# Hybrid decoder layer on eight cores: the mixer tile rebuilt around a folded gate, a later LayerNorm 1, token-major attention and centred values

## The chip, the cores and the metric

The kernel runs on the eight cores of one Trainium2 chip. Every core executes the same program on its own share of the batch: one prompt sequence of 4096 tokens and 16 of the 128 sample tokens. The cores don't exchange data. The metric is the device time in microseconds (us) of the slowest core.

## What is computed

One decoder layer, for a prompt group and a sample group, cut to what matters here (D = 1024, feed-forward width 2816, alpha = 2 ** 0.25):

```
shift, scale, gate = split(silu(c) @ w_ada + b_ada)          # once per sequence
z = (x * (1 + scale) + shift) @ w_in                         # 2816 columns
q, k, v, rq, rk, rv, rg = split(z)                           # 8 query heads, 2 key/value heads, 4 retention heads
att = softmax over a band of 128 keys and a learned sink     # rotary on 16 of 64 dims
ret = silu(rg) * group_norm(retention(rotary(rq), rotary(rk), rv)) * gn_w
x = LN1(alpha * x + (1 + gate) * (concat(att, ret) @ w_out))
x = LN2(alpha * x + (1 + gate2) * swiglu(x * (1 + scale2) + shift2))
```

Retention runs in chunks of 128 tokens and carries a 128 by 128 state per head. The sample group is one token per sequence and reads a key/value cache and a stored state.

## The kernel before, in words

The program has three stages, with a barrier between them at which every engine waits for all engines and all transfers. The **mixer stage** takes the prompt in 32 tiles of 128 tokens. The **sample stage** does the mixer of the sample tokens and computes the modulation vectors of the feed-forward layer. The **FFN stage** takes the prompt in eight groups of 512 tokens and then the 16 sample tokens.

Nobody writes the order of the instructions by hand. Each operation is recorded with the tiles that it reads and writes (`Prog.op`, L99; `Prog.dma`, L105). `_schedule` (L148) simulates the engines with estimated durations (`_est_ns`, L49) and picks, per engine, the operation that can start first; a tie goes to the lower priority number. `emit` (L206) writes each engine's list in that order, with semaphore waits. On the chip every engine and DMA queue works its list strictly in that order, so a wait holds up all that stands behind it. PSUM banks count as written by whoever reads them.

A mixer tile has three parts, which run one step apart from each other (loop at L726): `front(t)`, `back1(t-1)`, `back2(t-2)`.

`front` (L561) loads the tile transposed, by eight DMA transposes on SyncE's queue (`xT_load`, L563), scales it with the modulation (L573 on VectorE, L576 on ScalarE) and multiplies it with `w_in` in six column chunks (L583). The attention queries and keys get their rotary turn on VectorE (L556 to L559), the retention queries and keys by two products from PSUM (L598, L599) and two sums (L600, L602). ScalarE forms the sigmoid of the gate by three activations (L608 to L610). TensorE transposes queries and keys (L623 to L629); VectorE and ScalarE copy the results out (L631 is a VectorE copy of 128x1024).

`back1` (L633) forms attention scores by group and key block (L644), their exponentials (L646) and masks (L647), the weighted values (L653) and the row sums by a second set of matmuls with ones (L655), both with 512 columns and channel-major output, so that the division (L657 to L661) works on 128x512. Then comes retention: scores, output, the state update (L676) and its bf16 copy (L679), and the group norm with mean and variance (`gn_tail`, L684; sums at L690 and L692, the normalisation at L701, the gate at L703).

`back2` (L705) transposes the retention output, multiplies with `w_out` (L712, L713), applies the gate (L715), adds the residual (L716) and does LayerNorm 1 (`ln_tail`, L530: two ScalarE passes with sums at L533 and L534, a third at L541, two VectorE passes over 128x1024 at L542 and L543). The result is stored in f32 (`y1d`); after every fourth tile GpSimd's queue copies it to bf16 (`y1b`).

In the sample stage `ada` (L435) streams twelve chunks of modulation weights on GpSimd's queue through two slots and accumulates in the PSUM bank `pA`. The sample's state products (L825) accumulate in another bank, `pO`. State updates (L835, L836), state stores and the second half of the state loads follow, then the attention over the cache, whose values come by `s_ckt<-cv`.

In the FFN stage `ffn_group` (L941) loads each group of `y1b` by eight DMA transposes, scales it, runs 22 chunks of up and gate matmuls (L966, L968) with weights from a ring of four buffers, the activation (L970 to L974), and for each of four tiles the down matmuls (L980) with the gate, the residual and LayerNorm 2 (`ln2_tail`, L924). The hidden activations have two buffers.

## Time and profile before

| what | us |
|---|---|
| three timed runs: median (lowest to highest) | 2098.48 (2095.93 to 2102.63) |
| span of the profiled execution (core 0, the slowest) | 2104.8 |
| shortest span among its cores (core 7) | 2089.0 |
| TensorE matmul busy | 1659.9 (79%) |
| VectorE busy | 1149.5 (55%) |
| ScalarE busy | 1051.4 (50%) |
| GpSimd busy | 82.0 (4%) |

The profile gives one execution, on its slowest core. Its time is its span, 2104.8 us; no other time of that execution is known, and the three timed runs are other executions. Busy shares are means over stages that have different limits, so the views by stage, below, say more than this table. The granted clock is that of TensorE, where 1.00 is 2.4 GHz and 0.50 is 1.2 GHz. Ends of matmuls are modelled, so the distance between starts tells more than a duration.

### The profile page before, as it was taken

What the parts mean: (1) busy time and instruction counts of PE and PEld (TensorE: products, weight loads), DVE (VectorE), ACT (ScalarE), POOL (GpSimd) and SP (SyncE); (2) the same over time, 40 slices, a digit from 0 to 9 for tenths busy, and PEclk for the clock granted to TensorE, in tenths of its full rate; (3) what the DMA queues carried; (4) which work ended last, traced back from release to release, by engine and by line L of the source; (5) the groups of instructions that cost most, each with busy time, mean ns of one, the idle gap of its engine ahead of it and who ended that gap; (6) DMA issues with size and microseconds to landing.
All of it is one profiled execution on the core that took longest, in us unless ns stands there. A gap on an engine that the chain in (4) does not pass through costs nothing.

```text
span 2104.8 us, 30824 instructions; the slowest of 8 cores (2089.0 to 2104.8 us)
## 1 busy us (share of the span) xinstructions
PE 1659.9 (79%) x8819; PEld 805.3 (38%) x8968; DVE 1149.5 (55%) x2503; ACT 1051.4 (50%) x2122; POOL 82.0 (4%) x106
## 2 busy tenths in 40 slices
PE   0247888888888888274358999999999999999973
PEld 0123444434444343053323444444444444444432
DVE  0036999999999998342123443444535454535342
ACT  0025777777777776310134454453536454545432
POOL 3000010201100000011000000000000000000000
PEclk9978999999999999675568999999999999999985
DMA  9991349799897252298865445453536353544424
GB/s 160 151 140 40 101 96 151 101 146 149 151 146 124 75 127 66 69 179 134 157 147 153 133 152 141 128 168 110 177 94 190 101 174 117 160 130 132 159 82 160
DMA packets 230758, 277.35 MB, mean 132 GB/s; under 512 B 130000, under 2 KB 178432, under 8 KB 230048
## 3 DMA queue, kind: packets, MB, share of 16 engines
q1 hardware_dynamic: 148912, 220.84, 37.2%
q0 software_dynamic: 81680, 54.53, 24.9%
q8 instruction: 75, 1.23, 0.2%
q14 instruction: 91, 0.75, 0.1%
HBM read 274.83 MB, written 68.62 MB: 163 GB/s over the span
## 4 chain that ended last, share of the span: by engine, by line
PE 56%; DVE 12%; issue 11%; DMA 8%; ACT 7%; SPq 4%; another core or an unknown queue 1%; DVEq 0%; ACTq 0%; POOL 0%; POOLq 0%
PE pZ L980 15%; PE pS L966 13%; PE pO L968 6%; PE pK L968 6%; DMA s_xt<-wam 4%; PE pZ L712 3%; PE pZ L713 3%; PE pT L583 2%; SPq L116 2%; PE pZ L583 2%; SPq L119 2%; DMA s_wring<-wus 1%; PE pK L655 1%; DVE s_st L692 1%
## 5 line engine op out<-in xcount | busy, mean ns | idle before, releaser
L966 PE MATMUL pS<-s_h2T,s_wring 128*128 128x512 bf16 (+1 forms) x1556 | 342.4, 360 | 60.7 <-DMA s_wring<-wus 22.4
L980 PE MATMUL pZ<-s_win,s_hidT 128*128 128x512 bf16 (+1 forms) x1424 | 316.8, 382 | 5.2 <-DVE s_hidT L974 3.5
L973 DVE TENSOR_TENSOR s_sgt<-pS,s_sgt 128x512 f32<-128x512 f32 (+1 forms) x198 | 125.3, 633 | 336.6 <-ACT s_sgt L972 335.6
L583 PE MATMUL pZ<-s_win,s_hT 128*128 128x512 bf16 x993 | 241.4, 387 | 55.1 <-ACT s_st L697 30.6
L970 ACT ACTIVATE s_sgt<-pS 128x512 f32<-128x512 f32 (+1 forms) x198 | 108.6, 549 | 273.3 <-PE pS L966 263.5
L966 PEld LDWEIGHTS pS<-s_h2T,s_wring 128*128 128x128 bf16 x1584 | 144.0, 99 | 232.3 <-issue 71.8
L980 PEld LDWEIGHTS pZ<-s_win,s_hidT 128*128 128x128 bf16 (+1 forms) x1452 | 142.3, 98 | 178.1 <-issue 9.1
L968 PE MATMUL pO<-s_h2T,s_wring 128*128 128x512 bf16 (+1 forms) x777 | 171.3, 360 | 1.8 <-DVE s_sgt L973 0.9
L968 PE MATMUL pK<-s_h2T,s_wring 128*128 128x512 bf16 (+1 forms) x778 | 169.1, 356 | 0.7
L583 PEld LDWEIGHTS pZ<-s_win,s_hT 128*128 128x128 bf16 x1024 | 96.1, 99 | 181.8 <-issue 86.6
L972 ACT ACTIVATE s_sgt<-s_sgt 128x512 f32<-128x512 f32 (+1 forms) x198 | 115.4, 583 | 17.8 <-ACT s_sgt L971 0.7
L971 ACT ACTIVATE s_sgt<-s_sgt 128x512 f32<-128x512 f32 (+1 forms) x198 | 115.2, 582 | 16.8 <-ACT s_sgt L970 1.1
L927 ACT ACTIVATE s_jk<-s_rr 128x1024 bf16<-128x1024 f32 (+1 forms) x33 | 34.8, 1055 | 167.7 <-DVE s_rr L988 153.2
L583 PE MATMUL pT<-s_win,s_hT 128*128 128x256 bf16 (+1 forms) x512 | 96.7, 333 | 22.0 <-DVE s_tB L599 12.7
L968 PEld LDWEIGHTS pO<-s_h2T,s_wring 128*128 128x128 bf16 x792 | 72.9, 100 | 87.1 <-issue 6.3
L968 PEld LDWEIGHTS pK<-s_h2T,s_wring 128*128 128x128 bf16 x792 | 72.1, 99 | 83.1
L576 ACT ACTIVATE s_hT<-s_xTb,s_mT,s_sc 128x128 bf16<-128x128 bf16 x128 | 62.8, 491 | 69.5 <-DVE s_hT L573 69.1
L987 DVE TENSOR_TENSOR s_tm<-pZ,s_g 128x512 f32<-128x512 f32 x64 | 44.2, 690 | 86.5 <-PE pZ L980 86.3
L646 ACT ACTIVATE s_pex<-pS 128x512 bf16<-128x512 f32 x126 | 70.8, 588 | 26.6 <-PE pS L644 26.5
L712 PE MATMUL pZ<-s_WoA,s_attT 128*128 128x512 bf16 x253 | 66.8, 387 | 14.8 <-ACT s_retT L710 14.3
L583 PEld LDWEIGHTS pT<-s_win,s_hT 128*128 128x128 bf16 x512 | 46.5, 98 | 67.4 <-issue 42.9
L974 DVE TENSOR_TENSOR s_hidT<-pK,s_sgt 128x512 bf16<-128x512 f32 (+1 forms) x99 | 62.8, 634 | 9.8
(301 smaller groups left out, 2384.1 us busy)
## 6 DMA issues: line engine op xcount, KB each, us to landing
s_wring<-wus SPq DMA_DIRECT2D x198, 512.0 KB, 3.6
s_tab<-tabs SPq DMA_DIRECT2D x32, 512.0 KB, 7.9
s_xt<-xp SPq DMA_DIRECT2D x32, 512.0 KB, 6.3
y1d<-s_y SPq DMA_DIRECT2D x32, 512.0 KB, 7.0
s_yB<-y1d SPq DMA_DIRECT2D x32, 512.0 KB, 4.8
yp<-s_yo SPq DMA_DIRECT2D x32, 512.0 KB, 5.1
wus<-w_up POOLq DMA_DIRECT2D x44, 256.0 KB, 44.8
xbd<-xp POOLq DMA_DIRECT2D x8, 1024.0 KB, 29.8
```

Of the source, the lines that this page charges most:

```text
L576: P.op('act', lambda e, kc=kc: e.activation(out=hT[s2][:, kc, :], in_=xTb[s2][:, kc, :], func=AF.Identity, scale=sc1[:, kc, 0:1], bias=mT1 ...
L583: P.op('pe', [lambda e, kc=kc, pz=pz, n0=n0, nw=nw: e.matmul(pz[:, 0:nw], lhsT=hT[s2][:, kc, :], rhs=win[:, kc, n0:n0 + nw], start=(kc == ...
L646: P.op('act', lambda e, ps_=ps_, pe_=pe_: e.activation(out=pe_[:], in_=ps_[:], func=AF.Exp, scale=0.125), reads=[('pS', idx % 2)], writes= ...
L712: P.op('pe', [lambda e, hg=hg, nn=nn: e.matmul(pZ[nn][:], lhsT=attT[s2][:, hg, :], rhs=WoA[:, hg, nn * 512:(nn + 1) * 512], start=(hg == 0 ...
L713: [lambda e, h=h, nn=nn: e.matmul(pZ[nn][:], lhsT=retT[:, h, :], rhs=WoR[:, h, nn * 512:(nn + 1) * 512], start=False, stop=(h == 3)) for h ...
L966: P.op('pe', [lambda e, kc=kc, w=w, bi=bi: e.matmul(pG[bi][:, 0:ntok], lhsT=wring[w][:, kc, 0:128], rhs=h2T[hs][:, kc, 0:ntok], start=(kc ...
L968: P.op('pe', [lambda e, kc=kc, w=w, bi=bi: e.matmul(pU[bi][:, 0:ntok], lhsT=wring[w][:, kc, 128:256], rhs=h2T[hs][:, kc, 0:ntok], start=(k ...
L970: P.op('act', lambda e, bi=bi: e.activation(out=sgt[bi][:, 0:ntok], in_=pG[bi][:, 0:ntok], func=AF.Exp, scale=-1.0), reads=[('pG', bi)], w ...
L971: P.op('act', lambda e, bi=bi: e.activation(out=sgt[bi][:, 0:ntok], in_=sgt[bi][:, 0:ntok], func=AF.Ln, bias=1.0, scale=1.0), reads=[('sgt ...
L972: P.op('act', lambda e, bi=bi: e.activation(out=sgt[bi][:, 0:ntok], in_=sgt[bi][:, 0:ntok], func=AF.Exp, scale=-1.0), reads=[('sgt', bi)], ...
L973: P.op('dve', lambda e, bi=bi: e.tensor_tensor(out=sgt[bi][:, 0:ntok], in0=pG[bi][:, 0:ntok], in1=sgt[bi][:, 0:ntok], op=ALU.mult), reads= ...
L980: P.op('pe', [lambda e, c=c, nn=nn, j=j, mp=mp: e.matmul(pZ[nn][0:mp, :], lhsT=hidT[hs][:, c, j * 128:j * 128 + mp], rhs=wdn[:, c, nn * 51 ...
```

## The change

- **Folded gate.** `w_out` is multiplied once, at the start, by the gate (divided by alpha) and the group norm weights, from f32 rows that SyncE's queue loads. `back2` then only adds the residual to each PSUM half and stores the sum (`r1d`, f32). The sample stage loads `w_out` again, unfolded, on GpSimd's queue.
- **LayerNorm 1 in the FFN stage.** `ln1_group` loads four tiles of `r1d`, takes statistics with `bn_stats`, normalises once on ScalarE into bf16, which one DMA transpose per tile (SBUF to SBUF) turns, and once on VectorE into f32; weight and bias are applied on GpSimd. `h2T` then gets weight, bias and modulation in one VectorE pass. `y1b` is gone. LayerNorm 2 uses `bn_stats` too, and adds its bias on GpSimd.
- **Token-major attention.** The exponentials' block is the stationary operand and 65 columns move (64 values and a column of ones, which gives the row sum), so sums come with the values and the division works on 128x8 and 128x256. Scores of both key blocks go through one activation and one mask of 128x1024, in place.
- **Centred values.** The mean over each head is taken out of `w_in`'s value columns at the start (four mean columns are added to the last chunk, which restore the state outputs). The group norm then needs no mean: one square, one sum, and a product of PSUM, scale and gate.
- **The input** is transposed for four tiles at a time (`x_group`).
- **Moved work.** GpSimd does the rotary turn of attention and the bf16 copy of the state. ScalarE copies the transposed retention queries and keys. The sums of the retention rotary turn stay on VectorE, as before. The gate's sigmoid is multiplied straight from PSUM.
- **Banks and buffers.** `front` and `back2` share three PSUM banks `pZ`; `pO` and `pK` are gone, and the sample stage uses `pA` and `pB` in their place, `pA` for `ada` as well. The hidden activations have one buffer.
- **The planner** gets new estimates of durations and issue times, and other earliest times for the loads on GpSimd's queue.

The diff, cut to the lines that these points rest on:

```diff
+                tot += w * max(56.0, n / 2.4 + 3.0)
...
+                    tot += 185.0 + 0.833 * fd + 95.0 * nap + (190.0 if k.get('accum_out') is not None else 0.0)
...
+                    tot += 150.0 + fd * (2.2 if name == 'tensor_tensor' else 1.0)
...
+    SYNC_LAT = 200.0
...
+            issue_ns = 1300.0 * len(pairs)
...
+        pZ = [gst.enter_context(nc.psum_tensor("pZ%d" % i, [128, 512], F32)) for i in range(3)]
+        pS = gst.enter_context(nc.psum_tensor("pS", [128, 1024], F32))
+        pA = gst.enter_context(nc.psum_tensor("pA", [128, 512], F32))
+        pB = gst.enter_context(nc.psum_tensor("pB", [128, 512], F32))
...
+                    P.op('pe', [lambda e, j=j, jj=jj, kc=kc, wt=wt: e.matmul(pA[:, j * 17:(j + 1) * 17], lhsT=wt[:, kc, jj * 128:(jj + 1) * 128], rhs=scT[:, kc, :], start=(kc == 0), stop=(kc == 7))
+                                for kc in range(8)], reads=[wkey, 'scT'], writes=['pA'])
...
+                    P.op('dve', lambda e: e.tensor_reduce(out=wm, in_=wv, axis=AX.X, op=ALU.add), reads=[('win', 3)], writes=['mtmp'])
...
+                    P.op('dve', lambda e: e.tensor_copy(out=win[:, :, DFF:DIN], in_=wm), reads=['mtmp'], writes=[('win', 5)])
...
+                        P.op('dve', lambda e, kc=kc: e.tensor_tensor(out=wv[:, kc], in0=wv[:, kc], in1=wm[:, kc, :].unsqueeze(2).to_broadcast([128, 4, 128]), op=ALU.subtract),
...
+                        P.dma('sp', (xt[xi][:], w_out[kc * 128:(kc + 1) * 128, :]), writes=[('xt', xi)], semkey='xt%d' % xi)
...
+                            P.op('dve', lambda e, kc=kc, xi=xi: e.tensor_tensor(out=Wo[:, kc, :], in0=xt[xi][:], in1=g1[:], op=ALU.mult), reads=[('xt', xi), 'g1'], writes=['Wo'])
...
+                def x_group(gi):
+                    P.dma('sp', [(hTg[s][:, kc, :], xbd[gi * 512:(gi + 1) * 512, kc * 128:(kc + 1) * 128]) for kc in range(8)],
...
                 def front(t):
...
+                    if t % 4 == 1 and t + 3 < NT:
+                        x_group(t // 4 + 1)
...
+                        P.op('pe', [lambda e, kc=kc, pz=pz, n0=n0, nw=nw: e.matmul(pz[:, 0:nw], lhsT=hTg[hs][:, kc, (t % 4) * 128:(t % 4 + 1) * 128], rhs=win[:, kc, n0:n0 + nw], start=(kc == 0), stop=(kc == 7))
...
+                            P.op('act', lambda e, pz=pz, et=et: e.activation(out=et[:], in_=pz[:], func=AF.Exp, scale=-1.0), reads=[zkey], writes=[('etmp', s2)])
...
+                            P.op('dve', lambda e, pz=pz, et=et: e.tensor_tensor(out=sg[s3][:], in0=pz[:], in1=et[:], op=ALU.mult), reads=[zkey, ('etmp', s2)], writes=[('sg', s3)])
...
+                    P.op('pool', lambda e: e.tensor_tensor(out=tav, in0=rv_, in1=cb, op=ALU.mult), reads=[('rst', s2), 'ropeA'], writes=['ta'])
...
+                    P.op('act', lambda e: e.activation(out=rqkT[s3][:].rearrange("p a b -> p (a b)"), in_=pTb[:], func=AF.Copy), reads=['pT'], writes=[('rqkT', s3)])
...
+                    P.op('dve', lambda e: e.tensor_copy(out=qkT[s3][:].rearrange("p a b -> p (a b)"), in_=pTb[:, 0:640]), reads=['pT'], writes=[('qkT', s3)])
...
                 def back1(t):
...
+                        P.op('act', lambda e, pt=pt: e.activation(out=pt.rearrange("p a b c -> p (a b c)"), in_=pS[:, b0 * 512:1024], func=AF.Exp, scale=0.125),
...
+                        P.op('dve', lambda e, pt=pt: e.tensor_tensor(out=pt, in0=pt, in1=m2[:, b0:2, :].unsqueeze(2).to_broadcast([128, 2 - b0, 4, 128]), op=ALU.mult),
...
+                        P.op('pe', [lambda e, b=b, ks=ks, g=g, h=h: e.matmul(pAB[g][:, h * 65:(h + 1) * 65], lhsT=PT[g][:, b, h, :], rhs=Vx[ks][:, g, 0:65], start=(b == b0), stop=(b == 1))
...
+                    P.op('dve', lambda e: e.reciprocal(out=rdn[:], in_=dn[:]), reads=['dn'], writes=['rdn'])
...
+                        P.op('pool', lambda e: e.tensor_tensor(out=Sb[:], in0=S[:, :, 0:128], in1=Gt[:].rearrange("p (a b) -> p a b", a=4), op=ALU.mult), reads=['S', 'Gt'], writes=['Sb'])
...
+                    P.op('act', lambda e: e.activation(out=oq[:], in_=pA[:], func=AF.Square), reads=['pA'], writes=[oqk])
...
+                        P.op('dve', lambda e, h=h: e.scalar_tensor_tensor(out=ar[s2][:, 512 + h * 128:512 + (h + 1) * 128], in0=pA[:, h * 128:(h + 1) * 128], scalar=st4[:, 8 + h:9 + h],
...
                 def back2(t):
...
+                        P.op('dve', lambda e, pz=pz, xv=xv: e.tensor_tensor(out=xv, in0=pz[:], in1=xv, op=ALU.add), reads=[zkey, ('xt', s3)], writes=[('xt', s3)])
+                    P.dma('sp', (r1d[t * 128:(t + 1) * 128, :], xt[s3][:]), reads=[('xt', s3)], writes=[('r1d', t)], semkey='r1o%d' % s3)
...
+                P.dma('pool', [(WoA[0:64, :, :], wo_att[0]), (WoA[64:128, :, :], wo_att[1]),
...
+                            fns.append(lambda e, h=h, b=b: e.matmul(pA[0:NB, h * 128:(h + 1) * 128], lhsT=ZQ[:, h, b * NB:(b + 1) * NB], rhs=Ss[:, (b % 8) * 4 + h, :],
...
+                    P.op('pe', fns, reads=['ZQ'] + [('Ss', b) for b in range(8)], writes=['pA'])
...
+            hidT = [sb2("hidT%d" % i, [128, 22, 512], BF16) for i in range(1)]
...
+            def ln_stats(src, srck, stt, stk, eps, pp):
+                P.op('dve', lambda e: e.bn_stats(out=stt[pp, 0:6], in_=src[:, 0:512]), reads=srck, writes=[stk])
+                P.op('dve', lambda e: e.bn_stats(out=stt[pp, 6:12], in_=src[:, 512:1024]), reads=srck, writes=[stk])
+                P.op('dve', lambda e: e.bn_aggr(out=stt[pp, 12:14], in_=stt[pp, 0:12].rearrange("p (a b) -> p a b", a=2)), reads=[stk], writes=[stk])
+                P.op('act', lambda e: e.activation(out=stt[pp, 14:15], in_=stt[pp, 13:14], func=AF.Ln, bias=eps[pp, 0:1], scale=1.0), reads=[stk, 'epsa', 'epsl'], writes=[stk])
+                P.op('act', lambda e: e.activation(out=stt[pp, 15:16], in_=stt[pp, 14:15], func=AF.Exp, scale=-0.5), reads=[stk], writes=[stk])
+                P.op('dve', lambda e: e.scalar_tensor_tensor(out=stt[pp, 16:17], in0=stt[pp, 12:13], scalar=-1.0, in1=stt[pp, 15:16], op0=ALU.mult, op1=ALU.mult), reads=[stk], writes=[stk])
+            def ln1_group(gi):
+                hs = gi % 2
+                for j in range(4):
+                    t = gi * 4 + j
+                    ys_, yk = Y[t % 8], ('Y', t % 8)
+                    st_, sk = st6[j % 2], ('st6', j % 2)
+                    n_, nk = nb[j % 2], ('nb', j % 2)
+                    P.dma('sp', (ys_[:], r1d[t * 128:(t + 1) * 128, :]), reads=[('r1d', t)], writes=[yk], semkey='Y%d' % (t % 8))
+                    ln_stats(ys_[:], [yk], st_, sk, epsa, slice(0, 128))
+                    P.op('act', lambda e, n_=n_, ys_=ys_, st_=st_: e.activation(out=n_[:], in_=ys_[:], func=AF.Identity, scale=st_[:, 15:16], bias=st_[:, 16:17]), reads=[yk, sk], writes=[nk])
+                    P.dma('sp', (h2T[hs][:, :, j * 128:(j + 1) * 128], n_[:]), reads=[nk], writes=[('h2T', hs, kc) for kc in range(8)], semkey='h2T%d' % j, transpose=True)
+                    P.op('dve', lambda e, ys_=ys_, st_=st_: e.tensor_scalar(out=ys_[:], in0=ys_[:], scalar1=st_[:, 15:16], scalar2=st_[:, 16:17], op0=ALU.mult, op1=ALU.add), reads=[yk, sk], writes=[yk])
+                    P.op('pool', lambda e, ys_=ys_: e.tensor_tensor(out=ys_[:], in0=ys_[:], in1=l1w[:], op=ALU.mult), reads=[yk, 'ln1wb'], writes=[yk])
+                    P.op('pool', lambda e, ys_=ys_: e.tensor_tensor(out=ys_[:], in0=ys_[:], in1=l1b[:], op=ALU.add), reads=[yk, 'ln1bb'], writes=[yk])
+                for kc in range(8):
+                    hv = h2T[hs][:, kc, :]
+                    P.op('dve', lambda e, kc=kc, hv=hv: e.tensor_scalar(out=hv, in0=hv, scalar1=mw[:, kc:kc + 1], scalar2=mw[:, 8 + kc:9 + kc], op0=ALU.mult, op1=ALU.add),
...
+                P.op('pool', lambda e: e.tensor_tensor(out=rr_[pp, :], in0=rr_[pp, :], in1=ln2bb[pp, :], op=ALU.add), reads=[rk, 'ln2bb'], writes=[rk])
...
+                P.prio = float(gi)
+                up(gi, 512)
+                if gi + 1 < NG:
+                    P.prio = gi + 0.5
+                    ln1_group(gi + 1)
+                P.prio = gi + 0.2
+                down(gi)
```

## Rows read from the trace of the kernel before

**Rows 1.** Windows by stage: busy us (instructions) per engine, granted clock, DMA share, GB/s
```profile
209.00:825.00 616.00, 518.92 (x3002) 250.84 (x3056) 563.82 (x1426) 466.97 (x1064) 43.58 (x55) 1.00 0.77 121
825.00:862.00 37.00, 23.30 (x115) 10.32 (x114) 24.32 (x55) 22.37 (x46) 0.00 (x0) 0.77 0.16 54
...
1070.00:1090.00 20.00, 7.17 (x33) 5.46 (x35) 3.19 (x12) 5.61 (x8) 0.17 (x1) 0.50 0.93 234
...
1184.50:1997.00 812.50, 793.29 (x3611) 359.44 (x3683) 373.61 (x582) 407.67 (x679) 0.00 (x0) 1.00 0.46 142
```

**Rows 2.** Groups of VectorE, 209 to 825 us (28 tiles): count, busy, mean ns
```profile
L543 DVE TENSOR_TENSOR s_y<-s_rr,s_ln1bb 128x1024 f32<-128x1024 f32 x28 | 34.2, 1222 | 0.4 <-DVE s_tb L557 0.4
...
L676 DVE SCALAR_TENSOR_TENSOR s_S<-s_S,pK 128x128 f32<-128x128 f32 x112 | 32.1, 287 | 6.0 <-PE pK L673 0.3 <-DVE s_hT L573 0.2
L647 DVE TENSOR_TENSOR s_PT<-s_pex,s_mprev 128x512 bf16<-128x512 bf16 x56 | 23.5, 420 | 0.0
...
L661 DVE TENSOR_TENSOR s_attT<-pO,s_dsum 128x512 bf16<-128x512 f32 x28 | 19.3, 688 | 0.5
...
L631 DVE COPY s_rqkT<-pTb 128x1024 bf16<-128x1024 bf16 x28 | 19.1, 683 | 0.0
...
L602 DVE TENSOR_TENSOR s_rqh<-s_tA,s_tB 128x256 bf16<-128x256 f32 x29 | 12.2, 422 | 0.2
```

**Rows 3.** Chain that ended last, 800 to 1100 us: start, length, what
```profile
877.54 3.97 DMA y1d<-s_y
...
882.01 8.12 DMA y1b<-y1d
...
924.64 8.40 PE pO L825 x64
...
997.77 4.89 SPq L119
...
1025.73 18.05 DMA s_ckt<-cv
...
1089.95 3.19 PE pS L966 x7
```

**Rows 4.** Groups of VectorE, 1185 to 1997 us: the scaling of the FFN's input
```profile
L949 DVE TENSOR_SCALAR s_h2T<-s_xT,s_sc,s_mT 128x512 bf16<-128x512 bf16 x21 | 8.6, 411 | 13.4 <-PE pK L968 8.2 <-ACT s_h2T L952 5.1
```

**Rows 5.** Groups of ScalarE, 270 to 770 us: count, busy, mean ns
```profile
L646 ACT ACTIVATE s_pex<-pS 128x512 bf16<-128x512 f32 x91 | 51.1, 587 | 16.8 <-PE pS L644 16.8
...
L534 ACT ACTIVATE s_tm<-s_rr 128x1024 bf16<-128x1024 f32 x23 | 23.9, 1040 | 0.0
```

**Rows 6.** Timeline of TensorE: start us, length us, line, count
```profile
540.15 1.89 PE L583 MATMUL pT<-s_win,s_hT 128*128 128x512 bf16 x8
541.87 0.39 PE L628 MATMUL pTb<-s_idb,s_rqh 128*128 128x128 bf16 x4
542.10 0.39 PE L629 MATMUL pTb<-s_idb,s_rkh 128*128 128x128 bf16 x4
...
2041.30 0.36 PE L966 MATMUL pS<-s_h2T,s_wring 128*128 128x16 bf16 x8 [5.82 <-DVE s_h2T L960]
2041.52 0.36 PE L968 MATMUL pO<-s_h2T,s_wring 128*128 128x16 bf16 x8
```

**Rows 7.** A memset in the groups of GpSimd, whole span
```profile
L766 POOL MEMSET s_ZQ<- 128x1024 f32 x1 | 1.0, 977 | 0.0
```

**Rows 8.** Timeline of SyncE's queue: transposes at the start of the FFN
```profile
1070.63 10.31 SPq L116 DMA_TRANSPOSE s_xT<-y1b  x8
```

**Rows 9.** Timeline of TensorE: first and last query transpose, last mixer matmuls
```profile
124.25 0.39 PE L623 MATMUL pTb<-s_idb,s_qr 128*128 128x128 bf16 x4
...
824.82 0.39 PE L623 MATMUL pTb<-s_idb,s_qr 128*128 128x128 bf16 x4
...
861.24 1.03 PE L713 MATMUL pZ<-s_WoR,s_retT 128*128 128x512 bf16 x4
```

**Rows 10.** Timeline of GpSimd: the last modulation weights of the sample stage
```profile
990.81 0.87 POOL L119 DMA_DIRECT2D s_waring<-waf  x1 [18.68 <-PE pA L446]
```

758 lines of the change are left out of this document (357 added, 401 removed).

## The prediction

> **What bounds the kernel now.** I read the windows by stage first. In the mixer's steady part (209 to 825 us) VectorE is busy 563.8 of 616 us, 91.5%, TensorE 84%, ScalarE 76%, at a granted clock of 1.00 [rows 1]. The VectorE groups of that stretch have 28 tiles in them [rows 2], so a tile takes 22.0 us, 20.1 of them VectorE's. In the FFN (1184.5 to 1997 us, seven groups, each from its first down matmul to the next group's) TensorE is busy 793.3 of 812.5 us, 97.6% [rows 1]: that stage is TensorE's own. Between the two lies a chain: the last mixer store and its bf16 copy, the sample stage, the first load of the FFN [rows 3]. So the mixer is bound by VectorE, the FFN by TensorE, and the seams by latency; each part of the change is priced where it lies.
>
> **The mixer tile.** VectorE by pieces after the change, with durations of [rows 2]: retention rotary turn, kept, 4 x 0.69 + 4 x 0.42 = 4.44 us; gate 0.69; query and key copy of 640 columns 0.5 (between 0.42 for 256 elements and 0.68 for 1024); two masks of 1024 bf16 at 0.7 each, between one and two times the 0.42 of a 512 one; three small operations at 0.2 (nearest row 0.29 at 128 elements; taken lower, bounds 0 to 0.29); two attention divisions of 256 at 0.42; retention mask 0.69; state 4 x 0.29; one sum of squares 0.69; four products into the retention output 4 x 0.29; two residual adds 2 x 0.69; input scaling 0.41 [rows 4]. Sum 14.0 us. Gone are three passes of 1.22 us over 1024 f32 columns (L543; L542 and L716 have the same shape), most of the statistics, the 0.69 row-sum add and the attention rotary turn.
>
> ScalarE: seven operations of 512 at 0.6, four of 1024 at 1.05 [rows 5] and seven small ones at 0.25 (nearest row 0.59, bounds 0 to 0.59): 10.2 us, from 467/28 = 16.7.
>
> TensorE by distances of starts: eight matmuls of 512 columns take 1.72 us, 0.215 each; four transposes of 128 columns 0.23, 0.057 each; eight of 16 columns 0.22, 0.027 each [rows 6]. After: 40 x 0.215 = 8.6 for the projection, 8 x 0.11 for its last chunk, 16 x 0.215 = 3.44 for the output, 4 x 0.215 for scores, 16 of 65 columns at 0.04 (bounds 0.027 and 0.057), 21 transposes 1.2, 16 retention matmuls 0.91: 16.5 us. The same prices give 17.4 before.
>
> So TensorE becomes the fullest engine. I take the share at which the fullest engine ran before, 91.5%: 16.5/0.915 = **18.0 us a tile**. The lower bound is 17.0, nearly the FFN's 97.6%. The upper is 20.0: ScalarE's, VectorE's and TensorE's waits on each other, which the planner's new order lays out differently and no row shows. The three `pZ` banks serve eight uses per tile; the gate's bank is now held through three activations and a product, about 2.6 us, and a bank may be held 18.0 x 3/8 - 1.7 = 5 us past its matmuls, so it has room.
>
> GpSimd gets five two-input operations a tile, 992 elements per lane together. No row shows one. A memset writes 1024 elements in 0.98 us [rows 7]; one stream gives 1.0 us, three streams 3 us: both far below 18, so I cost it at nothing on the path. The cover is that the state copy is wanted one tile later. Were it gone, 3 us a tile would be the price. The Trainium skill ("GPSIMD Engine Reference", 3.1 Elementwise) speaks against this move: a two-input add of 2048 takes 4497 ns, about twice VectorE's time. By it 992 elements cost some 2.2 us (an estimate), between my bounds, and the sum would stay.
>
> Eight transposes of 512 rows take 10.3 us of SyncE's queue [rows 8]; four tiles together now cost one such block.
>
> **Sum, in us against the profiled span of 2104.8.**
> - Start: tile 0 was at its query transposes at 124.3 [rows 9]. Centring adds a sum over 4096 elements and eight subtractions behind the third weight chunk: 8 x 0.69 + 8 x 0.42 to 0.69, at most 11; some hides under the landing of the next chunk. +9, bounds 0 and 25. The folding of `w_out` (eight loads, eight products of 1.22) has two tiles' time before it is wanted: 0.
> - 31 tiles: 824.8 - 124.3 = 700.5 before [rows 9]; 31 x 18.0 + 5 for the start = 563. -137.5; bounds -168.5 (17.0) and -75.5 (20.0).
> - Drain: from the last transposes to the last matmul 862.3 - 824.8 = 37.5 [rows 9], VectorE busy 66% [rows 1]; with 30% of VectorE's work gone I take 28.5. Then LayerNorm 1, the store and the bf16 copy ran to 890.1 [rows 3], 27.8; two adds (1.4), a store (4.0) and a wait (0.5) replace them. -9 - 22 = -31, bounds -22 and -40.
> - Sample stage: the barrier opens once the copy has landed, at 890.1 [rows 3], and the FFN's transposes start at 1070.6 [rows 8]: 180. State products began at 924.6, in a bank of their own [rows 3]; now they write the bank in which `ada` accumulates, and must wait for all twelve weight chunks. The last weights left only at 990.8, after 18.7 of waiting for TensorE, which stood behind these very products [rows 10]. Without that wait and with 4 MB of `w_out` more on the queue I take its end at 95 after the opening (bounds 75 and 115). From the products to the end it was 146; 46 of these, from 997.8 to 1043.8, the chain spent in SyncE's queue behind the state stores and in the landing of the cache values, 18.1 alone [rows 3]; these can now go first. 95 + 100 + 3 - 180 = +18, bounds -10 and +45.
> - FFN start: the first up matmul came at 1090.0 [rows 3], 19.3 after the transposes began. Now 2 MB of broadcast vectors, 2 MB of tiles, 2 MB of weights and 2 MB of the next tiles are issued ahead of the first transpose; 8.4 MB at the 234 GB/s of that stretch [rows 1] is 36. Four transposes that wait for each other (they write the same keys) and eight scalings bring it to 50. Before, the 22 chunks (75.7) then took 94.5, 18.8 in stalls on loads; I keep 2. +31 - 17 = about +13, bounds -5 and +25.
> - FFN, seven groups: at 528 matmuls of 0.215 a group needs 113.5, seven 794.6, of 812.5. I take -8, bounds -16 and +15. LayerNorm 1 adds some 14 us of VectorE's time a group and GpSimd 12 passes of 1024, 12 to 36 by [rows 7], beside a VectorE busy 46% [rows 1]: hidden under TensorE; bare, they would cost 14. One buffer of hidden activations costs nothing, since TensorE runs down(g) before up(g+1) and can do one chunk ahead. A transpose from SBUF has no row: 1.3 to 10.3 us of queue, and the ring's four buffers cover 13.8.
> - Tail: statistics by two VectorE passes in place of two ScalarE passes, the bias on GpSimd: -1.
>
> 9 - 137.5 - 31 + 18 + 13 - 8 - 1 = **-137.5**. The profiled execution would take 1967.3. Its span stands 6.3 above the median of 2098.48, and the forecast for the median is **1961**.
>
> **The rivals.**
> - *Engines wait in turn*, 20.0 a tile: +62, 2023. For: the old order left VectorE waiting too, with TensorE at 84%. Against: every engine but TensorE gets a quarter emptier or more.
> - *The shared port*: GpSimd's operations hold VectorE up. Were all 3 us of them added to VectorE's 14.0, 17.0/0.915 = 18.6 to 18.9 a tile, +28, 1989. The Trainium skill ("Advanced Engine Details and Errata", VectorE Performance Modes) says that the second Vector SBUF port is shared with GpSimd and that the two block each other. No row here has both at work on tensors.
> - *A tight mixer*, 17.0: -31, 1930. For: VectorE and ScalarE would be only 82% and 60% busy.
> - *The seams cost their upper ends*, sample +45 and FFN start +25: 2000.
> [...]
> - *Not what it says*: something else, such as the transfers (DMA share 0.77 in the mixer [rows 1]), holds the tile at 22: +124, 2085. Against: the change takes a store and two copies out of that traffic.
>
> **How the numbers follow.** Forecast 0.45, turns 0.15, port 0.08, tight 0.14, seams 0.10, clock 0.05, not what it says 0.03. The range of 1890 to 2040 takes in the tight mixer with good seams (1961 - 31 - 40) and 20.0 a tile with part of the bad ones (2023 + 17); clock, 2085 and some tails are left out, 0.15 to 0.2. A measurement of this kernel tells 0.3%, 6 us, from no change. Every case but the clock is faster by more; 0.02 is kept for no change between the last two cases: 0.93, 0.02, 0.05.
>
> **What would show it.** TensorE 90% or more busy in the mixer at 1.00, VectorE near 78%, tiles 18 apart: right. TensorE at 82% with VectorE and ScalarE in its waits: turns. Longer two-input VectorE operations beside GpSimd's: the port. State products that start 95 after the barrier, cache values landed before: the sample step. First up matmul 50 after the second barrier: the FFN start. Wrong would be a granted clock under 0.9 in the mixer, or a weight ring that runs dry behind the transposes.

## The result, and the profile after

The changed kernel takes **2128.48 us** (median of four, 2125.89 to 2130.94) against 2099.24 for the kernel before on the same chip: ratio **1.0143, interval [1.0124, 1.0162]**, slower by 1.4%. The forecast was 1961 and a range of 1890 to 2040. Because the chips differ by up to 0.4%, the experiments below are compared by their ratio to the kernel before on their own chip; the changed kernel stands at 1.0143 in that scale.

The profiled execution has a span of 2129.3 us on core 2, 24.5 more than the 2104.8 that the prediction's sum was made against. The same stages cut from both traces, with the forecast of each step:

```
stage (us)                                          before   after  change  forecast  bounds
start, to tile 0's query transposes                  124.3   136.8   +12.5      +9     0 to +25
31 tiles, to tile 31's query transposes              700.5   686.2   -14.3    -137.5   -168.5 to -75.5
drain, to the opening of the sample stage             65.3    34.8   -30.5     -31     -40 to -22
sample stage, to the first issue of the FFN          180.5   198.5   +18.0     +18     -10 to +45
FFN start, with the first 22 up chunks               113.8   131.6   +17.8     +13     -5 to +25
seven FFN groups                                     812.5   833.1   +20.6      -8     -16 to +15
tail                                                 108.0   108.4    +0.4      -1
```

The mixer and its drain gave 45 us back, and the other stages cost 69: that is the result. Five of the seven steps came out within 5 us of the forecast. Two did not: the tiles, by 123 us, and the FFN groups, by 29. (The row of the groups before follows the prediction's window, which ends at 1997. The last group's first down matmul stands at 1995.7; by it the seven groups took 811.4 and the tail 109.1, so the changes of these two rows are +21.7 and -0.7.)

The windows by stage of the changed kernel (three stretches of the mixer, then the seven FFN groups; columns as in [rows 1]):

```profile
209.00:400.00 191.00, 143.03 (x947) 72.34 (x961) 97.65 (x234) 71.24 (x140) 40.52 (x61) 0.95 0.69 111
400.00:600.00 200.00, 159.59 (x1063) 81.47 (x1080) 113.96 (x272) 85.89 (x165) 46.09 (x68) 0.96 0.71 125
600.00:780.00 180.00, 149.81 (x1024) 77.06 (x1041) 109.17 (x261) 77.03 (x152) 29.03 (x47) 1.00 0.32 89
1187.90:2020.90 833.00, 800.15 (x3631) 358.59 (x3706) 466.67 (x703) 367.66 (x621) 178.47 (x76) 1.00 0.45 138
```

Against [rows 1] VectorE fell from 91.5% to 61% of its time (109.17 of 180 in the quietest stretch) and ScalarE from 76% to 43%, as the sum of operations said. But TensorE did not rise into the room: it stands at 83% there and 75% ahead of 400 us. No engine is full in the mixer any more, and the tile still takes 20.8 us. TensorE's query transposes, on its timeline, show the pitch:

```profile
136.80 0.44 PE L617 MATMUL pTb<-s_idb,s_qk 128*128 128x128 bf16 x5
...
719.05 0.44 PE L617 MATMUL pTb<-s_idb,s_qk 128*128 128x128 bf16 x5 [0.68 <-POOL s_qk L608]
739.84 0.44 PE L617 MATMUL pTb<-s_idb,s_qk 128*128 128x128 bf16 x5 [0.67 <-POOL s_qk L608]
...
823.03 0.69 PE L617 MATMUL pTb<-s_idb,s_qk 128*128 128x128 bf16 x5 [2.39 <-POOL s_krf L611]
```

The median distance is 20.8. Three distances stand out: 32.2 behind tile 2, and 36.7 behind tiles 7 and 11 (the expectations call them tiles 3, 7 and 11). So the 123 us have two parts: 2.8 us more than forecast at every tile (31 x 2.8 = 87), and 36 that come mostly from the three long ones: 43 over the pitch, plus 11 of smaller delays at the other groups, less 13 for two quick first tiles of 14 us, less 5 that were forecast.

**Where a tile's 20.8 us go.** TensorE's waits from 600 to 780 us, 8.65 tiles (what it waited for, us in total, times, longest):

```profile
PE pTb L614 <- DVE s_rqk L580: 11.6, 9, 1.8
PE pZ L690 <- ACT s_arT L686: 6.1, 8, 0.8
PE pTb L617 <- POOL s_qk L608: 4.2, 7, 0.7
PE pZ L561 <- ACT s_rst L565: 1.9, 3, 1.2
```

With four smaller ones they add up to 27.7, 3.2 us a tile, put down to VectorE, ScalarE and GpSimd in turn, none above 1.8. The chain that ended last runs through all four engines within one tile (start, length, what):

```profile
719.05 0.44 PE pTb L617 x5
...
722.05 1.03 ACT s_arT L686
...
723.21 3.61 PE pZ L690 x16
...
733.56 0.61 ACT s_etmp L586
...
735.26 0.42 ACT s_etmp L588
...
735.78 0.28 ACT s_qk L591
...
736.60 0.30 DVE s_S L662
...
737.03 0.52 POOL s_tb L606
...
739.23 0.36 POOL s_qk L608
```

These rows show what waits behind what: the gate's three activations (L586 to L588) stand on ScalarE ahead of the small copies of the last chunk (L591), GpSimd's rotary sums wait for those, and TensorE's transposes wait for the sums. Of GpSimd's five operations in that stretch the state copy, 1.26 us, lies between the rotary products and the rotary sums.

**The long tiles.** ScalarE behind tile 7, on its timeline: it waits 16.9 us for a group's transposes, with the softmax of the tile in progress queued behind the scaling of a later group.

```profile
303.17 0.81 ACT L539 ACTIVATE s_hTg<-s_hTg,s_mT,s_sc 128x512 bf16<-128x512 bf16 x1 [16.90 <-DMA s_hTg<-xbd]
303.88 1.00 ACT L632 ACTIVATE s_PT<-pS 128x1024 bf16<-128x1024 f32 x1
```

The transposes of two groups in SyncE's queue, and the issue of an input copy on GpSimd's:

```profile
191.67 11.12 SPq L123 DMA_TRANSPOSE s_hTg<-xbd  x8
...
277.20 23.80 SPq L123 DMA_TRANSPOSE s_hTg<-xbd  x8
```

```profile
282.79 0.69 POOL L126 DMA_DIRECT2D xbd<-xp  x1
```

With no copy beside them a group's eight transposes took 11.1 us, close to the 10.3 of [rows 8]; with a 1 MB bf16 copy issued 5.6 us into them they took 23.8. Groups 1, 3 and 4 met a copy (21.3, 23.8 and 20.7 us), groups 2, 5, 6 and 7 did not (10.8 to 11.6), and the first three are the three long tiles. Group 0 is turned ahead of the first tile.

**The FFN.** The three longest of TensorE's waits over the seven groups, and the passes of VectorE and GpSimd (1240 to 1900 us; count, busy, mean ns):

```profile
PE pA L980 <- DVE s_hidT L986: 10.8, 7, 1.5
PE pZ L999 <- DVE s_rr L1001: 7.5, 6, 2.0
PE pS L978 <- DVE s_sgt L985: 4.0, 7, 0.7
```

```profile
L985 DVE TENSOR_TENSOR s_sgt<-pS,s_sgt 128x512 f32<-128x512 f32 x129 | 88.8, 689 | 166.5 <-ACT s_sgt L984 166.5
...
L1008 DVE TENSOR_TENSOR s_rr<-s_rr,s_ln2wb 128x1024 f32<-128x1024 f32 x21 | 30.2, 1440 | 13.6 <-ACT s_rr L1007 13.6
L961 DVE TENSOR_SCALAR s_Y<-s_Y,s_st 128x1024 f32<-128x1024 f32 x22 | 29.6, 1345 | 8.8 <-ACT s_nb L959 8.8
...
L948 DVE SCALAR_TENSOR_TENSOR s_st<-s_st 128x1 f32<-128x1 f32 x43 | 24.2, 563 | 15.9 <-ACT s_st L947 15.9
```

```profile
L962 POOL TENSOR_TENSOR s_Y<-s_Y,s_ln1wb 128x1024 f32<-128x1024 f32 x22 | 51.9, 2357 | 49.8 <-DVE s_Y L961 49.8
```

A group takes 119.0 us instead of 116, and TensorE's waits lie at the seam between the down matmuls of one group and the up matmuls of the next. All of them add up to 26.8 us in the seven groups, against 15.4 before. One seam on the timeline of TensorE:

```profile
1340.98 3.92 PE L978 MATMUL pS<-s_h2T,s_wring 128*128 128x512 bf16 x15
1346.88 11.34 PE L999 MATMUL pZ<-s_win,s_hidT 128*128 128x512 bf16 x43 [1.98 <-DVE s_rr L1001]
1359.76 1.89 PE L980 MATMUL pA<-s_h2T,s_wring 128*128 128x512 bf16 x8 [1.54 <-DVE s_hidT L986]
```

Up matmuls of the next group (L978, L980) stand ahead of the fourth tile's down matmuls (L999). The product that VectorE writes into the hidden activations (L986), and with it the PSUM bank of L980, comes only when these down matmuls have read the one buffer.

### The profile page after: what moved, and what is told of

The parts are those of the page before. It is cut to its first block, busy times and chain, and to the rows that moved or that the text cites. A ratio compares the mean times of both kernels' runs of the same rounds, so it can differ in the third digit from the quotient of the medians.

```text
span 2129.3 us, 29327 instructions; the slowest of 8 cores (2102.0 to 2129.3 us)
## 1 busy us (share of the span) xinstructions
PE 1630.8 (77%) x9199; PEld 805.9 (38%) x9348; DVE 1047.8 (49%) x2010; ACT 765.4 (36%) x1416; POOL 401.7 (19%) x360
## 4 chain that ended last, share of the span: by engine, by line
PE 55%; DMA 10%; issue 9%; DVE 9%; ACT 8%; SPq 5%; another core or an unknown queue 2%; POOL 1%; DVEq 0%; ACTq 0%; POOLq 0%
PE pZ L999 11%; PE pS L978 11%; PE pZ L561 10%; PE pA L980 6%; PE pZ L690 5%; PE pB L980 5%; SPq L123 3%; DMA s_xt<-wam 3%; DMA s_waring<-waf 2%; SPq L126 2%; ACT s_arT L686 1%; DMA s_wring<-wus 1%; DMA yp<-s_rr 1%; DVE s_st L948 1%
## 5 line engine op out<-in xcount | busy, mean ns | idle before, releaser
L978 PE MATMUL pS<-s_h2T,s_wring 128*128 128x512 bf16 (+1 forms) x1558 | 339.1, 357 | 68.4 <-DVE s_h2T L966 39.6
L561 PE MATMUL pZ<-s_win,s_hTg 128*128 128x512 bf16 (+1 forms) x1475 | 331.4, 368 | 62.1 <-DVE s_hTg L536 37.5
L999 PE MATMUL pZ<-s_win,s_hidT 128*128 128x512 bf16 (+1 forms) x1422 | 319.6, 384 | 21.0 <-DVE s_rr L1001 12.7
L978 PEld LDWEIGHTS pS<-s_h2T,s_wring 128*128 128x128 bf16 x1584 | 143.7, 98 | 238.6 <-issue 75.8
L1009 POOL TENSOR_TENSOR s_rr<-s_rr,s_ln2bb 128x1024 f32<-128x1024 f32 (+1 forms) x33 | 77.6, 2352 | 756.6 <-DVE s_rr L1008 746.6
L561 PEld LDWEIGHTS pZ<-s_win,s_hTg 128*128 128x128 bf16 x1536 | 140.9, 99 | 205.1 <-issue 91.3
L999 PEld LDWEIGHTS pZ<-s_win,s_hidT 128*128 128x128 bf16 (+1 forms) x1452 | 141.9, 98 | 197.5 <-issue 33.0
L980 PE MATMUL pA<-s_h2T,s_wring 128*128 128x512 bf16 (+1 forms) x778 | 169.7, 357 | 14.3 <-DVE s_hidT L986 12.1
L980 PE MATMUL pB<-s_h2T,s_wring 128*128 128x512 bf16 (+1 forms) x777 | 168.9, 356 | 1.8 <-DVE s_hidT L986 1.0
L690 PE MATMUL pZ<-s_Wo,s_arT 128*128 128x512 bf16 x509 | 122.7, 397 | 23.3 <-ACT s_arT L686 22.8
L605 POOL TENSOR_TENSOR s_ta<-s_rst,s_ropeA 128x160 f32<-128x160 f32 x32 | 18.2, 568 | 575.8 <-ACT s_rst L592 575.8
L983 ACT ACTIVATE s_sgt<-s_sgt 128x512 f32<-128x512 f32 (+1 forms) x198 | 115.6, 584 | 17.1 <-ACT s_sgt L982 1.1
L980 PEld LDWEIGHTS pA<-s_h2T,s_wring 128*128 128x128 bf16 x792 | 71.4, 99 | 101.2 <-issue 22.0
L980 PEld LDWEIGHTS pB<-s_h2T,s_wring 128*128 128x128 bf16 x792 | 71.5, 98 | 84.7 <-issue 3.2
L632 ACT ACTIVATE s_PT<-pS 128x1024 bf16<-128x1024 f32 (+1 forms) x64 | 64.8, 1012 | 98.2 <-PE pS L628 98.2
L962 POOL TENSOR_TENSOR s_Y<-s_Y,s_ln1wb 128x1024 f32<-128x1024 f32 x32 | 75.3, 2354 | 82.7 <-DVE s_Y L961 60.2
## 6 DMA issues: line engine op xcount, KB each, us to landing
xbd<-xp POOLq DMA_DIRECT2D x8, 1024.0 KB, 16.9
```

The costliest lines, as they stand in the source:

```text
L561: P.op('pe', [lambda e, kc=kc, pz=pz, n0=n0, nw=nw: e.matmul(pz[:, 0:nw], lhsT=hTg[hs][:, kc, (t % 4) * 128:(t % 4 + 1) * 128], rhs=win[:, ...
L632: P.op('act', lambda e, pt=pt: e.activation(out=pt.rearrange("p a b c -> p (a b c)"), in_=pS[:, b0 * 512:1024], func=AF.Exp, scale=0.125), ...
L690: P.op('pe', [lambda e, kc=kc, nn=nn, pz=pz: e.matmul(pz[:], lhsT=arT[s2][:, kc, :], rhs=Wo[:, kc, nn * 512:(nn + 1) * 512], start=(kc == ...
L962: P.op('pool', lambda e, ys_=ys_: e.tensor_tensor(out=ys_[:], in0=ys_[:], in1=l1w[:], op=ALU.mult), reads=[yk, 'ln1wb'], writes=[yk])
L978: P.op('pe', [lambda e, kc=kc, w=w, bi=bi: e.matmul(pG[bi][:, 0:ntok], lhsT=wring[w][:, kc, 0:128], rhs=h2T[hs][:, kc, 0:ntok], start=(kc ...
L980: P.op('pe', [lambda e, kc=kc, w=w, bi=bi: e.matmul(pU[bi][:, 0:ntok], lhsT=wring[w][:, kc, 128:256], rhs=h2T[hs][:, kc, 0:ntok], start=(k ...
```

## The experiments

### The order, GpSimd, or TensorE itself?

**Chunk order.** A tile's six projection chunks are emitted with the attention keys and queries first and the gate ahead of the values. Nothing is added, removed or moved to another engine; the planner lays out the same work anew.

```
-                    for ci in range(6):
+                    for ci in (5, 0, 1, 2, 4, 3):
```

> Only the order in which a tile's six projection chunks are emitted changes (5, 0, 1, 2, 4, 3 in place of 0 to 5): the attention keys and queries come first and the gate before the values, so the planner has TensorE work to put under the rotary sums and the gate. No instruction is added or moved to another engine. Order theory (engines wait in turn; TensorE waits 3.2 us of each 20.8): steady pitch 17.8-19.0, 2050-2085. Rival GpSimd (its four sums and the state copy hold the tile): same sums at the same length, pitch 20.3-21.3, 2115-2140. Rival TensorE (its own work is larger than priced, 17.6 busy of 20.8): at 91.5% busy not under 19.2, 2075-2085. The long pitches behind the groups' transposes may stay or go by where the copies fall now: plus or minus 30.

Measured: ratio **0.9656 [0.9639, 0.9674]**, 2027.17 us. The pitch is 18.4 at nearly every tile, and the 31 tiles took 593.7. TensorE's waits, 400 to 700 us (16.3 tiles), have shrunk to 1.8 a tile, and those for GpSimd's sums and for VectorE's rotary turn have gone from the list, of which these are the first three:

```profile
PE pTb L684 <- DVE s_qkT L619: 11.4, 15, 1.0
PE pTb L617 <- ACT s_rqkT L616: 6.3, 15, 1.3
PE pB L636 <- DVE s_PT L634: 5.1, 2, 2.5
```

The windows, 600 to 700 us:

```profile
600.00:700.00 100.00, 93.18 (x643) 49.03 (x655) 67.34 (x157) 46.14 (x89) 19.01 (x30) 1.00 0.36 90
```

TensorE is at 93%. GpSimd does the same five operations in the same time (400 to 700 us: 3.1 us a tile in both, the state copy 1268 ns against 1265). So neither GpSimd nor the size of TensorE's work held the tile at 20.8; the order did. Some 18 us of the gain on the 31 tiles are not pitch but collisions: the copies now fall elsewhere, and only the distance behind tile 2 is long, at 38.4.

**Rotary sums back on VectorE.** The four operations at L605 to L608 (and two of the last tile) are issued on VectorE.

```
-P.op('pool', lambda e: e.tensor_tensor(out=tav, in0=rv_, in1=cb, op=ALU.mult), reads=[('rst', s2), 'ropeA'], writes=['ta'])
+P.op('dve', lambda e: e.tensor_tensor(out=tav, in0=rv_, in1=cb, op=ALU.mult), reads=[('rst', s2), 'ropeA'], writes=['ta'])
...
```

> The four attention rotary operations of a tile go from GpSimd back to VectorE; the state copy stays on GpSimd. Rival GpSimd: a tile's last chunk to its query transposes takes 4.2 us, of which GpSimd's five operations are 3.1; if they hold the tile, the pitch falls from 20.8 to 17.5-18.5, 2030-2065. Order theory: TensorE's wait for them is 0.7 of the 3.2 us that it waits per tile, and VectorE gets 1.2 us more in its queue: pitch 20-21.3, 2105-2145.

Measured: 1.0109 [1.0093, 1.0125]; the pitch stayed 20.8 exactly. TensorE's waits, 600 to 780 us:

```profile
PE pTb L614 <- DVE s_rqk L580: 11.2, 9, 1.4
PE pTb L617 <- ACT s_qk L564: 8.3, 9, 0.9
```

The wait for GpSimd is gone, and the same instruction (L617) now waits for ScalarE's copy of the queries, 0.9 at each tile where it had waited up to 0.7. Removing one engine from a chain of turns shows the next one; it does not shorten the turn.

**Half of the order.**

```
-                    for ci in range(6):
+                    for ci in (5, 0, 1, 2, 3, 4):
```

> Only half of the reordering: chunk order 5, 0, 1, 2, 3, 4, the attention keys and queries first, the values and the gate last as in the changed kernel. If GpSimd's rotary sums, late behind the last chunk, were all that the order cures: pitch 18.2-18.8. If the gate's three activations ahead of what the next tile needs cost their part too: 19.0-20.2. If the attention chunks do not matter: 20.5-21.

Measured, one run: 2148.00 us, 1.02 of the kernel before on its chip, and none of the three cases. Distances between 540 us and the end alternate between about 20.5 and 23.9 (median of all 22.1), and at every second tile the last chunk's matmuls wait 2.1 for the gate's product. The windows show the sign that the prediction had named for being wrong, a granted clock under 0.9 in the mixer:

```profile
400.00:600.00 200.00, 157.40 (x969) 80.13 (x968) 102.54 (x242) 76.55 (x146) 41.42 (x61) 0.85 0.69 107
600.00:800.00 200.00, 172.78 (x1097) 88.50 (x1097) 112.01 (x266) 82.12 (x158) 33.88 (x53) 0.90 0.40 94
```

From 400 to 600 us the granted clock was 0.85, and this stretch holds a wait of 17.2 us, where a group's transposes met an input copy (25.9 us of SyncE's queue). But the clock was low without such a wait too: 0.90 from 600 to 800 us, where no wait is longer than 2.1. Part of these stretches ran at the lower of the two levels. The changed kernel kept 0.95 to 1.00 at a pitch of 20.8. Nor are the waits what makes these tiles longer: from 600 to 800 us they take 14% of TensorE's time (27.5 of 200), in the changed kernel 15% (27.7 of 180). What grew is TensorE's busy time, from 17.3 to 19.1 us a tile, at the lower clock. So the run does not tell what half of the order would give at a granted clock of 1.00, and it leaves open which of the two moves brings the gain. As measured, the attention chunks alone did not bring it.

### The copies and the transposes

```
-semkey='xbd%d' % (c4 % 2), slack=0.0, not_before=max(110e3, c4 * 75e3 - 60e3))
+semkey='xbd%d' % (c4 % 2), slack=0.0, not_before=(110e3, 175e3)[c4 - 1] if c4 < 3 else c4 * 88e3 - 20e3)
```

> Moves only the times at which the queue of GpSimd issues the bf16 copies of the input, so that each lies about half way between two groups of transposes. Collision theory: in the changed kernel the transposes of groups 1, 3 and 4, which started beside such a copy, took 14 to 25 us against 11 to 12 for groups 2 and 5, and ScalarE and VectorE stood 13 to 17 us behind them at tiles 3, 7 and 11 (pitch 32, 37, 37 in place of 20.8). Apart, all groups take 10 to 13 us, the three long pitches fall to 21 to 24, and the median goes from 2128 to 2085-2100. Rival, the transposes are slow because of the tile's own loads and the weight copies, or the four-tile group is too large for the two buffers: the long pitches stay, 2122-2135. Steady pitch 20.8 by both.

Measured: 1.0015 [1.0003, 1.0028], 1.3% under the changed kernel (27 us). Groups 1 to 7 took 10 to 14 us of the queue each; the group that took 23.8 now shows

```profile
271.77 13.38 SPq L123 DMA_TRANSPOSE s_hTg<-xbd  x8
```

and the three long tiles became 22.0, 26.9 and 23.1. The 31 tiles fell from 686.2 to 651.0 at an unchanged pitch of 20.8. The collision theory holds; the median of 2102.07 lies 2 us beyond the edge of the expected range, and one tile, at 26.9, above the expected 21 to 24.

### The sample stage

The modulation sums get the idle bank pZ2.

```
-        def ada(wsrc, bb, bnm, mT, mnm, slots, not_before=0.0):
+        def ada(wsrc, bb, bnm, mT, mnm, slots, not_before=0.0, acc=None):
+            ac, ak = acc or (pA, 'pA')
...
-for kc in range(8)], reads=[wkey, 'scT'], writes=['pA'])
+for kc in range(8)], reads=[wkey, 'scT'], writes=[ak])
...
-(waring[:, i, :, :], ('waring', i), 'wa%d' % i) for i in range(2)])
+(waring[:, i, :, :], ('waring', i), 'wa%d' % i) for i in range(2)], acc=(pZ[2], ('pZ', 2)))
```

> In the sample stage the modulation sums (ada) get a PSUM bank that is idle there (pZ2), instead of the bank of the state products; nothing else changes. Bank theory (a term of the prediction's sum): in the changed kernel the state products start 88.7 us after the stage opens, behind the last of twelve weight chunks, and end the stage at 198.5; with a bank of their own they start at 45-60, the stores and the cache values go earlier, and the stage takes 172-188: the median 2128 to 2103-2120. Rival, the weight chunks hold the stage's end anyway, through the modulation that the next stage needs: stage 194-200, 2122-2133.

Measured: 1.0029 [1.0005, 1.0052], 1.1% under the changed kernel. The last store of the mixer and the state products, on the chain of the changed kernel:

```profile
852.50 4.56 DMA r1d<-s_xt
...
946.50 9.76 PE pA L838 x64
```

and with the bank of their own (one line further down in this kernel):

```profile
858.24 5.64 DMA r1d<-s_xt
...
910.61 8.74 PE pA L839 x64
```

89 us became 47, and the stage (to the first issue of the FFN, 1043.3) 179 instead of 198.5. The term +18 was right in size, and the reason given for it, the shared bank, is shown. Its parts in the changed kernel were off and made up for each other: the products came 89 behind the opening (forecast 95), and from there to the end it took 110 (forecast 103). The forecast had the load of the cache values ahead of the state stores. It was not: it left at 1021.3, behind the second half of the stores, and landed within 6 us, before the matmuls that read the values (1032.5).

### The FFN groups

**GpSimd beside VectorE.** First the last bias alone goes to VectorE, then all three passes of the stage.

```
-P.op('pool', lambda e: e.tensor_tensor(out=rr_[pp, :], in0=rr_[pp, :], in1=ln2bb[pp, :], op=ALU.add), reads=[rk, 'ln2bb'], writes=[rk])
+P.op('dve', lambda e: e.tensor_tensor(out=rr_[pp, :], in0=rr_[pp, :], in1=ln2bb[pp, :], op=ALU.add), reads=[rk, 'ln2bb'], writes=[rk])
```

The second run has this line and the same exchange of engine in the two of LayerNorm 1:

```
-P.op('pool', lambda e, ys_=ys_: e.tensor_tensor(out=ys_[:], in0=ys_[:], in1=l1w[:], op=ALU.mult), reads=[yk, 'ln1wb'], writes=[yk])
+P.op('dve', lambda e, ys_=ys_: e.tensor_tensor(out=ys_[:], in0=ys_[:], in1=l1w[:], op=ALU.mult), reads=[yk, 'ln1wb'], writes=[yk])
...
```

> The last bias addition of the feed-forward stage (one pass of 1024 per tile, 2.35 us on GpSimd) goes to VectorE. Theory: in the changed kernel it stands behind the two LayerNorm 1 passes in GpSimd's queue, so the output store and with it one of the two result buffers is late, and VectorE, then TensorE, wait (VectorE 2.9 us for the store ahead of the last tile of a group): seven groups from 833 to 810-822, the median 2128 to 2105-2118. Rival, the one buffer of hidden activations makes the groups longer: they stay 830-838, the median 2122-2135.

> All three passes that the feed-forward stage has on GpSimd (two of LayerNorm 1, the last bias) go to VectorE, so GpSimd does no tensor work there. Port theory: beside GpSimd's passes VectorE's passes over SBUF are stretched (weight product 1.44 in the changed kernel, 1.92 and bias sum 2.09 in the kernel with the bias on VectorE, against 1.22 before); without them all are 1.20-1.25 and the 128x1 operation 0.15-0.17 instead of 0.56, and a group takes 114.5-118 instead of 119.0: the median 2098-2122. Rival, VectorE's queue itself is too long (the kernel with the bias on VectorE: 122.9 a group): three passes more make it 122-127, the median 2150-2185.

Measured: the bias alone 1.0301 [1.0266, 1.0337], seven groups 860.2; all three 1.0154 [1.0125, 1.0184], seven groups 834.6. Neither theory had the time of either run. VectorE's groups with the bias alone, beside GpSimd's two passes:

```profile
L1009 DVE TENSOR_TENSOR s_rr<-s_rr,s_ln2bb 128x1024 f32<-128x1024 f32 x22 | 45.9, 2087 | 0.6
L1008 DVE TENSOR_TENSOR s_rr<-s_rr,s_ln2wb 128x1024 f32<-128x1024 f32 x22 | 42.3, 1922 | 12.5 <-ACT s_rr L1007 12.3
```

and with no pass on GpSimd:

```profile
L1008 DVE TENSOR_TENSOR s_rr<-s_rr,s_ln2wb 128x1024 f32<-128x1024 f32 x21 | 25.6, 1220 | 11.2 <-ACT s_rr L1007 11.2
L1009 DVE TENSOR_TENSOR s_rr<-s_rr,s_ln2bb 128x1024 f32<-128x1024 f32 x21 | 25.6, 1217 | 0.5
L961 DVE TENSOR_SCALAR s_Y<-s_Y,s_st 128x1024 f32<-128x1024 f32 x22 | 17.8, 810 | 16.9 <-ACT s_nb L959 16.9
...
L948 DVE SCALAR_TENSOR_TENSOR s_st<-s_st 128x1 f32<-128x1 f32 x43 | 6.6, 154 | 18.0 <-ACT s_st L947 17.3
```

The stretching beside GpSimd is real: 1.22 to 2.09 us for the bias sum, and in the changed kernel 0.81 to 1.35 for L961 and 0.15 to 0.56 for a 128x1 operation. The two runs lie 25.6 us apart in the seven groups, with the bias on VectorE in both. Taking the stretching away altogether left the groups of the changed kernel as they were. That alone does not settle it, since the three passes also made VectorE's queue longer. The four-part version below does: its weight product was stretched too (1.60), and its groups took no longer than before. The stretching is not what made them longer.

**Store slack, third buffer, late loads.** The planner holds every store back by 12 us. The result is now summed, normalised and stored in one buffer, so in the planner's plan that buffer came free late, and it put two or three up chunks of the next group ahead of the fourth tile's down matmuls, as on the seam shown above.

```
-rr_[pp, :]), reads=[rk], semkey='yo%d' % sl, final=True)
+rr_[pp, :]), reads=[rk], semkey='yo%d' % sl, final=True, slack=0.0)
```

> Only the planner's estimate of the feed-forward output store: no slack of 12 us on it. Theory: the result buffer is now summed, normalised, biased and stored in place, so with the slack the planner holds that the third and fourth tile's down matmuls cannot be evacuated in time, and puts two or three chunks of the next group's up matmuls ahead of the fourth tile; these chunks cannot write the single buffer of hidden activations, and TensorE waits at both ends. Without the slack the four tiles stand in a row and seven groups take 800-818 instead of 833: the median ratio to before falls from 1.0143 to 1.000-1.008. Rival, the single hidden buffer costs the same wherever the fourth tile stands: 828-838, ratio 1.012-1.017.

Measured: 1.0089 [1.0053, 1.0124], seven groups 818.0: five of them 114.5 to 116.3, two still 119 to 120. TensorE's waits fall from 26.8 to 14.5, and the tail from 108.4 to 102.0. VectorE's waits for the output store, 13.0 us over the seven groups in the changed kernel, had been its sign. The single runs of this kernel lie between 2106.30 and 2124.67, and the profile is of the fastest. So the ratio gives the gain, 0.5% (its interval touches that of the changed kernel), and the 15 us of the groups are what the best of the runs shows.

```
-            rr2 = [sb2("rr2%d" % i, [128, D]) for i in range(2)]
+            rr2 = [sb2("rr2%d" % i, [128, D]) for i in range(3)]
...
-                sl = j % 2
+                sl = t % 3
```

> A third result buffer in the feed-forward stage, with the store's slack as it was. If the buffer itself, held from evacuation through the store, is what puts the fourth tile behind the up chunks: the tiles stand in a row again, seven groups 800-818, and VectorE's waits for the output store (13.0 us in the changed kernel's groups) go to under 2. If only the planner's estimate mattered and the store is in time on the chip: groups as in the run without slack, with no further gain. Rival of the single hidden buffer: 828-838.

Measured, one run: 2124.32 us, seven groups 830.8. The four tiles stand in a row and no wait for the store is left, but TensorE waits at the seam for VectorE's gate products instead, 1.7 and 1.8 us in the group from 1309 us on. The buffer is not the whole cause.

```
-reads=[('r1d', t)], writes=[yk], semkey='Y%d' % (t % 8))
+reads=[('r1d', t)], writes=[yk], semkey='Y%d' % (t % 8), slack=40000 if gi else 0.0)
```

> Only the planner's time for the tile loads of LayerNorm 1 in the feed-forward stage: 40 us later than their buffers come free (first group as it was). Seam theory: the planner starts a load as soon as its buffer is free, so LayerNorm 1 of the group after next runs beside the down matmuls and their own LayerNorm, where VectorE's queue is fullest, and the first gate products of the next group come late; moved into the up matmuls it leaves TensorE's waits at 1 to 3 us a group: seven groups 804-822 instead of 833, ratio to before 1.002-1.010. Rival, the second LayerNorm's own work behind the last down matmul makes the waits: 828-836, ratio 1.012-1.017. Rival, the late loads meet the weight loads and the transposes miss their group: over 836.

Measured: 1.0248 [1.0214, 1.0282], seven groups 858.1. The seam theory falls. Among the up matmuls LayerNorm 1 does more harm than at the seam: there a chunk of up and gate matmuls takes 3.5 us and needs VectorE's product to free its bank, and TensorE waited 27.6 us for it in the seven groups against 4.0.

**The start of the stage.**

```
-reads=[nk], writes=[('h2T', hs, kc) for kc in range(8)], semkey='h2T%d' % j, transpose=True)
+reads=[nk], writes=[('h2Tj', hs, j)], semkey='h2T%d' % j, transpose=True)
...
-writes=['ln1wb', 'ln1bb', 'ln2wb', 'ln2bb'], semkey='c3')
+writes=['ln1wb', 'ln1bb', 'ln2wb', 'ln2bb'], semkey='c3', not_before=8e3)
```

> At the start of the feed-forward stage the four transposes of a group get keys of their own, so that they no longer wait for each other, and the four broadcast vectors are issued behind the tile loads. From the end of the sample stage to the first up matmul it took 51 us in the changed kernel (forecast 50). By the prediction's reasons for that step, the transposes in turn and the loads ahead of them: 28-38, the ratio to before falls from 1.0143 to 1.004-1.010. Rival, the tile loads and the weights of the first chunks alone hold the start: 45-52, ratio 1.011-1.016.

Measured: 1.0145 [1.0124, 1.0167], no change. From the first issue (1056.0) to the first up matmul (1109.9) it is 53.9. The first transpose still took 18.8 to land beside the loads, and the other tiles still waited for one of two intermediate buffers. So the forecast of 50 was right (51.1 in the changed kernel), and one of its reasons, the keys, was not what decides. The other, the loads ahead of the first transpose, is not settled: the broadcast vectors moved behind the tile loads, but they were still issued ahead of that transpose.

### The parts together

Three parts: chunk order, copies (at `c4 * 75e3 + 15e3` from the third on, half way between the groups of that order) and bank. Then with the output store's slack removed as the fourth; with the late loads as well; and, in place of these, with the third buffer and the looser start.

> The chunk order 5, 0, 1, 2, 4, 3, the input copies halfway between the groups' transposes of that order, and the bank of its own for the modulation sums, together. Order theory: the parts add: pitch 18.4 at all tiles from 3 on but for 1 to 2.5 at a group, 31 tiles in 565-580 (593.7 with the order alone), the sample stage 10-25 shorter: the median 1975-2005. Rival, what one part gives comes back as another wait (copies that now collide with weight copies; the sample stage bound by its loads): 2010-2027.

> Chunk order, copies between the transposes, the bank for the modulation sums (together 0.951 of before), and the output store without slack (0.5% alone). If they add: ratio 0.943-0.948. If the feed-forward stage gives it back, as where a third buffer was added too (0.951): 0.949-0.952.

> The four parts and the late loads. By the seam theory seven groups take 797-812 and the first up matmul comes up to 5 us earlier, since two groups' loads no longer stand ahead of it: ratio 0.935-0.944. By either rival no better than the four parts: 0.943-0.952.

> The chunk order, the copies between the transposes, the bank for the modulation sums, the store without slack with three result buffers, and the looser start of the feed-forward stage, together; the computation is the changed kernel's. If the gains add (ratio 0.951 for the first three, 0.7 to 1.2% for the buffers, 0.5 to 0.9% for the start): ratio 0.930-0.941, 1955-1980. If the feed-forward stage only moves its waits: 0.945-0.951.

Measured: three parts 0.951 [0.9493, 0.9527]; **four parts 0.9398 [0.9348, 0.9449]**, 1970.75 us; late loads added 0.9489 [0.9452, 0.9527]; buffer and start added 0.9509 [0.9483, 0.9535]. Three parts met the order theory's range (31 tiles 579.8, median 2002.01). Four parts came out below both of their cases. The late loads, and the buffer with the start, ended in their rivals' ranges, with seven groups at 836.4 and 832.2. Four parts is the best version found, 6% faster than the kernel before. The single gains from 1.0143 (4.9, 1.3, 1.1 and 0.5 points) would give 0.936; the first three together gave 1.0 less than their sum, and the store without slack 1.1 on top of them in place of 0.5. Its windows, and its product with the second LayerNorm's weight (1240 to 1800 us):

```profile
600.00:700.00 100.00, 93.37 (x670) 49.52 (x669) 68.23 (x162) 48.65 (x98) 20.52 (x34) 1.00 0.38 96
1058.00:1868.50 810.50, 798.45 (x3704) 360.47 (x3705) 453.90 (x703) 369.92 (x621) 194.37 (x76) 1.00 0.48 142
```

```profile
L1009 DVE TENSOR_TENSOR s_rr<-s_rr,s_ln2wb 128x1024 f32<-128x1024 f32 x19 | 30.3, 1597 | 9.8 <-ACT s_rr L1008 9.8
```

TensorE is at 93% in the mixer and 98.5% in the FFN; the 31 tiles took 579.0 and the seven groups 810.5, and the profiled span is 1967.8.

## Why the prediction was wrong

- **What bounds the kernel before:** right. VectorE's time a tile fell by over a third (20.1 to 12.6), and no run shows it as the bound again.
- **Prices of the operations:** nearly right. In the run with the chunk order VectorE at 67.3% of an 18.4 us tile is 12.4, against 14.0, and TensorE at 93.2% is 17.1, against 16.5. GpSimd's five operations took 0.57 + 0.53 + 1.27 + 0.35 + 0.37 = 3.1, just beyond the upper bound of 3. The Trainium skill ("GPSIMD Engine Reference", 3.1 Elementwise) has 4497 ns for 2048, which is 2.2 for these 992 elements by length alone (an estimate); the trace is close to that rate in the FFN (2.36 for 1024) and lies above it for short operations. That it costs "nothing on the path" did not hold: the reason covered the state copy, but that copy stood between the rotary products and the rotary sums, and TensorE waited 0.5 a tile for the sums. Without them on GpSimd the pitch stayed the same.
- **"I take the share at which the fullest engine ran before, 91.5%"**: this is the step that failed. That share was VectorE's in a plan laid out around a full VectorE. When VectorE was emptied no engine inherited it. TensorE's in-order queue stood behind handoffs from three engines, and the planner placed the new work such that it reached 83%. The rival "engines wait in turn" described this, with a price of 20.0 against 20.8 measured and a chance of 0.15. The chunk order shows that the forecast's share was there to be had: 93%, 18.4 us against 18.0, the rest being TensorE's work of 17.1 in place of 16.5. The upper bound of 20.0 was too low as well: it was not worked out from a chain of waits.
- **Not priced at all: the groups' transposes beside the input copies.** "four tiles together now cost one such block" was true only where the block ran alone. Four tiles at once make the block rare, but an in-order ScalarE and VectorE wait for all of it. Three collisions cost some 43 us, and the 31 tiles were 35 shorter with the copies moved apart.
- **FFN, -8:** "One buffer of hidden activations costs nothing, since TensorE runs down(g) before up(g+1)" held only where that order held. In the changed kernel the planner put up chunks ahead of the fourth tile's down matmuls, and then the one buffer held VectorE's products, and TensorE (10.8 us in the seven groups). The step missed that the result's buffer is now held through the store, which changes the plan at the seam. Without the store's slack the groups measured 818.0 in the profiled run and 810.5 in the best version, about what they took before, and there with one hidden buffer. "Hidden under TensorE" holds in that version: it has the same LayerNorm passes on GpSimd and VectorE. A second hidden buffer in the changed kernel was not tried. Why two groups of the run without slack stay at 119, and why a third result buffer gave nothing, stays open.
- **The shared port:** a true mechanism given the wrong place. In the mixer VectorE's PSUM products kept their 0.69 us beside GpSimd; in the FFN its passes over SBUF were stretched. The Trainium skill ("Advanced Engine Details and Errata", VectorE Performance Modes) says that VectorE's second SBUF port is shared with GpSimd, and that GpSimd's instructions and VectorE's two-port ones block each other. The FFN's rows agree for the pass with one tensor as input (L961, 0.81 to 1.35); the passes with two inputs, which are not among that section's two-port ones, were stretched as well.
- **The clock:** the sign that the prediction named, a granted clock under 0.9 in the mixer, did not show in the changed kernel (0.95, 0.96 and 1.00). Only the half order ran below, and not because of longer waits.
- **Start, drain, sample stage, FFN start, tail:** right in size. For the sample stage the run shows the stated reason, though two of its parts were off and cancelled. For the FFN start the reasons are not shown, and "+31 - 17" is 14, not 13.

With four small changes and none of arithmetic (the order of the chunks, the times of the copies, a bank, the planner's slack for a store) the kernel reached 1970.75, half a per cent from the forecast of 1961. That closeness is in part luck: its 31 tiles took 579.0 where the forecast had 563, and its seven groups 810.5 where it had 804.5, but the sample stage, with a bank of its own, took 179.5 where the forecast had 198.5, and the tail 99.3 in place of 107. The forecast priced the work of a tile nearly right; the changed kernel had not the order to go with it.

## What to carry to other kernels

Emptying the full engine gives its time back only if the order of the work lets another engine fill; before counting on it, add up the waits of the next-fullest engine along one period. The share at which the old engine ran says nothing of the new one: here it was 91.5%, and TensorE reached 83% in one order and 93% in another. When the waits of a period are spread over several engines and none is long, try the order of emission before moving work from engine to engine. When many small transfers are gathered into one large one, look for what else is in flight at that moment and who queues behind it.

## What the runs showed of the hardware that was not expected

- A group's eight transposes of 512 rows took 10 to 14 us of SyncE's queue alone (15.8 once, in the half order) and 20 to 27 when a 1 MB bf16 copy of the input started beside them.
- Beside GpSimd's two-input passes (2.36 us for 1024 f32) VectorE's two-input passes over SBUF went from 1.22 to 2.09 us on average and a 128x1 operation from 0.15 to 0.56, while products with one operand in PSUM kept 0.69.
- The half order's granted clock from 600 to 800 us was 0.89 to 0.91 on all eight cores, the changed kernel's from 600 to 780 us 1.00 on all eight. TensorE's waits hardly differ: 13 to 15% of the time against 14 to 16%, the longest 2.1 us against 1.8. In the FFN both had 1.00. What in the order lowers the clock no run shows.
